# Moving pieces of projection work between windows of an attention pipeline, and taking the low-part subtraction at once instead of one step later, in a two-block transformer kernel on one core

### What does this kernel compute?

```
def hybrid_layer(x, mem, ...):
    h = rms_norm(x, norm_mix_g)
    proj = h @ w_in
    rq, rk, rv, rg, pv, nq, nk, nv, mq = jnp.split(proj, 9, axis=-1)
    ret  = bidirectional_retention(rotary(rq), rotary(rk), rv) ; gated by silu(rg)
    pool = multiscale_pool(pv, pool_w, pool_scale)
    na   = neighbourhood_attention(rms_norm(nq), rms_norm(nk), nv, na_rpb)
    mo   = memory_attention(rms_norm(mq), rms_norm(mk), mv)
    up = einsum('bsnc,ncd->bsnd', [ret, pool, na, mo], w_branch)
    x = x + (sigmoid(h @ w_gate) * up).sum(branches) @ w_out
    return x + swiglu(rms_norm(x, norm_ffn_g))

def second_block(x, mem, positions, ...):
    for layer in range(2):
        x = x + mixers[layer](rms_norm_2(x, ...))   # 0: sliding window + MLA, 1: dilated windows
        x = x + memory_cross_attention(rms_norm_2(x, xn), rms_norm_2(mem, mn), wq, wkv, wo)
        x = x + swiglu(rms_norm_2(x, fn), wg, wu, wd)
    return rms_norm_2(x, final_norm)
```

### Which lines change?

Three parts. In the list of pieces of the first block's attention (`front`) some pieces stand in other windows: (RET, 1, "Cg") goes from window 3 to 4, (na, 1, "Cv") from 5 to 6, (na, 1, "Tv") and (RET, 0, "Cv") stand in window 7 with (RET, 0, "Cp"), and in window 3 the decay table (RET, 1, "D") comes behind (RET, 0, "Ck"). The order of the weight chunks stays as it was. In the second block's first attention the column copy before the chunk of (mla, 2, "Cm") is taken at the end of window 9 instead of window 8; it is the same chunk. And VectorE's `lo` of an attention output, which was kept back (`n.owed`) until behind the next S (in `run`) or behind the next S and N (in `cross_attention`), is now issued at O itself.

```
@@ front
-        [(RET, 0, "X"), (RET, 1, "D"), (RET, 0, "Ck"), (RET, 1, "Cg")],
-        [(RET, 1, "X"), (RET, 1, "Cq")],
-        [(RET, 1, "Ck"), (na, 1, "Cv")],
-        [(na, 1, "Tv"), (RET, 0, "Cv")],
-        [(RET, 0, "Cp")],
+        [(RET, 0, "X"), (RET, 0, "Ck"), (RET, 1, "D")],
+        [(RET, 1, "X"), (RET, 1, "Cg"), (RET, 1, "Cq")],
+        [(RET, 1, "Ck")],
+        [(na, 1, "Cv")],
+        [(na, 1, "Tv"), (RET, 0, "Cv"), (RET, 0, "Cp")],
@@ second
     after = {2: [(LAT, 1, "Ws")], 5: [(mla, 2, "Ws")], 6: [(mla, 1, "Ws")],
-             8: [(mla, 1, "Ws")], 12: [(mla, 1, "Ws")]}
+             9: [(mla, 0, "Ws")], 12: [(mla, 1, "Ws")]}
@@ vector engine, run
-            n.owed = None
-
-            def pay():
-
-                if n.owed:
-                    owed, n.owed = n.owed, None
-                    lo(*owed)
-
             def run(steps):
                 gs = {}
                 for what, ph, p, a in steps:
-                    if what != "S":
-                        pay()
...
-                            n.owed = low, mine, high
-                pay()
+                            lo(low, mine, high)
@@ vector engine, cross_attention
                 for what, k in cross_steps(ph.layer):
                     p, half = divmod(k, 2)
-                    if what not in "SN":
-                        pay()
...
                     elif what == "O":
                         n.take("pv_done")
                         if half:
-                            n.owed = b_lo[:, ph.out + p], po[p % 2][:, :], b_hi[:, ph.out + p]
-                pay()
+                            lo(b_lo[:, ph.out + p], po[p % 2][:, :], b_hi[:, ph.out + p])
```

### What did one profiled run look like?

The page is one execution under the profiler, slowest core; times in us unless marked ns, Lnnn a source line. Parts: engine busy times, 40 slices in busy tenths (PEclk is TensorE's granted clock), DMA queues, the critical chain, the costliest instruction groups (busy, mean ns, idle before and its releaser), DMA issues.

```text
span 2989.4 us, 43163 instructions
## 1 busy us (share of the span) xinstructions
PE 2940.1 (98%) x13960; PEld 2371.0 (79%) x13960; DVE 1344.2 (45%) x2202; ACT 680.2 (23%) x1364; POOL 2176.4 (73%) x3010
## 2 busy tenths in 40 slices
PE   8999999999999999999999999999999999999998
PEld 7768888888877688888888887788887777888886
DVE  6753243122466532552436766522237775431223
ACT  5421111010243211210102444410012333310101
POOL 8557777787875577787889665577778446787875
PEclk9999999999999999999999999999999999999999
DMA  5212223222331222322224222232222112222222
GB/s 189 77 65 92 99 92 113 94 99 99 103 135 66 70 93 99 109 99 99 95 95 144 105 85 68 71 99 92 98 99 99 64 64 85 97 94 99 98 93 92
DMA packets 80903, 285.79 MB, mean 96 GB/s; under 512 B 8720, under 2 KB 9616, under 8 KB 79472
## 3 DMA queue, kind: packets, MB, share of 16 engines
q1 hardware_dynamic: 76432, 266.65, 26.3%
q10 hardware_dynamic: 4320, 17.11, 1.6%
HBM read 279.20 MB, written 4.33 MB: 95 GB/s over the span
## 4 chain that ended last, share of the span: by engine, by line
PE 89%; DVE 8%; ACT 2%; issue 1%; DMA 0%; DVEq 0%; SPq 0%; ACTq 0%
PE pd L722 41%; PE pa L722 40%; PE pd L1015 2%; PE po L1056 1%; PE pa L777 1%; PE pa L1027 1%; DVE t L204 1%; DVE work L200 1%; ACT work L192 1%; DVE pair L204 1%; PE pd L1078 1%; DVE qk L196 1%; DVE qk L204 0%; DVE work L216 0%; PE pa L824 0%
## 5 line engine op out<-in xcount | busy, mean ns | idle before, releaser
L668 POOL TENSOR_TENSOR w_lo<-w_raw,w_hi 128x256 fp32r<-128x256 f32 x2004 | 1542.1, 801 | 41.8
L663 POOL TENSOR_SCALAR w_hi<-w_raw 128x512 fp32r<-128x512 f32 x1002 | 636.1, 654 | 744.0 <-PE pa L722 412.0
L722 PE MATMUL pa<-h_hi,w_hi 128*128 128x512 f32 (+1 forms) x1912 | 753.2, 394 | 4.8 <-DVE t L204 3.5
L722 PE MATMUL pa<-h_hi,w_lo 128*128 128x512 f32 (+1 forms) x1912 | 741.3, 388 | 0.0
L722 PE MATMUL pa<-h_lo,w_hi 128*128 128x512 f32 (+1 forms) x1912 | 741.0, 388 | 0.0
L722 PEld LDWEIGHTS pa<-h_hi,w_hi 128*128 128x128 f32 x1912 | 358.9, 188 | 105.4 <-issue 26.2
L722 PEld LDWEIGHTS pa<-h_hi,w_lo 128*128 128x128 f32 x1912 | 358.9, 188 | 74.1
L722 PEld LDWEIGHTS pa<-h_lo,w_hi 128*128 128x128 f32 x1912 | 359.3, 188 | 73.3 <-issue 2.2
L722 PE MATMUL pd<-b_hi,w_hi 128*128 128x512 f32 x992 | 389.0, 392 | 6.1 <-DVE b_lo L196 2.6
L722 PE MATMUL pd<-b_lo,w_hi 128*128 128x512 f32 x992 | 386.1, 389 | 0.0
L722 PE MATMUL pd<-b_hi,w_lo 128*128 128x512 f32 x992 | 386.1, 389 | 0.0
(11 more groups left out here) (221 smaller groups left out, 3098.5 us busy)
## 6 DMA issues: line engine op xcount, KB each, us to landing
w_raw<-in_w SPq DMA_DIRECT2D x501, 512.0 KB, 3.2
mrg<-in_nabias ACTq DMA_DIRECT2D x2, 2048.0 KB, 10.8
x_res<-in_x SPq DMA_DIRECT2D x8, 256.0 KB, 6.3
mrg<-in_mem ACTq DMA_DIRECT2D x2, 1024.0 KB, 4.8
kept_mem<-m_hi ACTq DMA_DIRECT2D x2, 1024.0 KB, 5.3
out_y<-mrg ACTq DMA_DIRECT2D x8, 256.0 KB, 2.1
mrg<-in_mem SPq DMA_DIRECT2D x1, 1024.0 KB, 8.5
vbuf<-in_count ACTq DMA_DIRECT2D x2, 512.0 KB, 3.5
```

Of the source, the lines that this page charges most:

```text
L663: ins = nc.gpsimd.tensor_scalar(w_hi[:, j, half], raw[:, j % RR, half], 1.0, 1.0, ALU.mult, ALU.mult)
L668: ins = nc.gpsimd.tensor_tensor(w_lo[:, j, part], raw[:, j % RR, part], w_hi[:, j, part].bitcast(F32), ALU.subtract)
L722: ins = mm(out, a, b, start=(first and k == 0 and e == 0), stop=(last and k == k_n - 1 and e == 2))
```

### How fast was the old version?

| | |
|---|---|
| median of 3 runs | 2991.18 us (2991.05 to 2992.46) |
| the profiled execution's own time | 2991.18 us |
| its span in the profile | 2989.4 us |
| TensorE matmul busy | 2940.1 us (98%) |
| VectorE busy | 1344.2 us (45%) |
| ScalarE busy | 680.2 us (23%) |
| GpSimd busy | 2176.4 us (73%) |
| granted TensorE clock, mean | 0.998 |

### What was predicted before the run?

The prediction took TensorE to bound the kernel, its matmuls busy for 2940.1 of 2989.4 us. First block 0, column copy +0.7 and cross-attention +4.5 us summed to about +5 us, giving 2996 us, range 2990 to 3001.

### What happened to the run time?

Run time went up by 0.55%.

The changed kernel takes 3008.52 us in the median (3006.52 to 3012.37, 5 runs) against 2991.61 us (2991.05 to 2994.0, 5 runs): +16.9 us, ratio 1.0055 with a 95% interval of 1.0044 to 1.0066. The profiled execution took 3007.9 us, with a span of 3006.1 us.

What follows compares the result with a forecast made beforehand.

Steps and rivals of the forecast that it cites:

- TensorE gets neither more nor less work, so only its waits can move: Whole kernel: TensorE's matmuls, busy 2940.1 of 2989.4 us, keep the same work; only its short waits on other engines move.
- In the first block a rope's wait of 1.14 us goes, the value transposes' wait stays, sum 0: First block: rope wait (1.14 us) goes, value transposes' wait stays 2 to 4 us; sum 0, -2 to +3 us.
- In the windows with a projection the 0.69 us of the low part hides under 5.4 us of matmuls: Windows with a projection: the low part's 0.69 us hides under 5.4 us of matmuls, with no term in the sum.
- In the cross-attention's bare steps each low part costs 1.5 us, three times, 4.5 us: Cross-attention steps without a projection: maximum about 1.7 us later, 1.5 us each, twice in layer 0, once in 1: +4.5 us.
- The later column copy costs 0.7 us: Second block's first attention, window 9: the copy ends about when TensorE wants the chunk or 1 us after; +0.7 us.

### Why was the prediction wrong: idle time also cost TensorE its clock, and the low part did not hide beside a projection?

The forecast was 2996 us (2990 to 3001) and 62% for no change; the kernel takes 3008.52 us, 16.9 us (0.55%) more. The way, slower, was inside the forecast with 33%; the size was not. Summed by stage in the profiled execution, the 16.7 us are about 5 us of granted clock and 2.7 us of waits in the first block, 2.7 us in the sliding-window attention, 1.8 us at the column copy, 3.8 us in the two cross-attentions, and 0.6 us elsewhere. By edit, the low part taken at once is the dearest: as the only change it made the kernel 13.1 us slower, its own first-block clock loss included, the list of windows alone 7.4 us and the column copy alone 3.2 us. The 5 us are the first block's 7.8 us less the 2.7 us that are left there when useless matmuls fill TensorE's waits and the clock stays up. The low-clock rows give the same by themselves: TensorE worked for 4.8 and 5.5 us of the two stretches of 6.8 us, and at half speed it lost half of that, about 5.2 us (an estimate). Against the forecast's sum of 5.2 us (0 + 0.7 + 4.5), 5.1 us of clock, 2.7 us of waits in the first block, 2.7 us in the sliding-window attention and 1.1 us more at the column copy are too few, and 0.7 us in the cross-attentions too many.

1. *TensorE gets neither more nor less work, so only its waits can move.* This step failed, and it is the largest single part. The matmuls are the same 13960, but they were busy for 2947.1 us instead of 2940.1 us, and 5.0 of these 7.0 us lie in the attention of the first block's two layers, where the granted clock fell from 2.4 to 1.2 GHz for 6.8 us each. TensorE had idled 2.42 us, done 1.1 us of score matmuls and gone idle again when the clock fell, 0.04 us into this second wait in layer 0 and 0.45 us in layer 1; the second wait lasted 2.04 and 1.81 us, and the work behind it ran at half speed. Before the change TensorE idled 1.87 us there at one time and the clock held. That the idle time is the cause, and not the order of the pieces, is shown by filling it: with the new list of windows alone the kernel took 7.4 us more than before, and with the same list and 15 useless matmuls per layer in those two waits it took 0.3 us more. The useless matmuls took no wait off the chain of the data, as the transposes behind them started at the same time (139.33 against 139.51 us); they only kept TensorE active. In the whole changed kernel the granted clock of 138 to 144 us was 0.57, and 1.00 with 16 such matmuls per layer in the two waits. The Trainium skill, in "TensorE: Matmul & The Clock Gate", section "What's actually happening", puts it so: "the default state is throttled, and activity releases the throttle". By that rule useless activity holds the clock as well as useful work does, and these traces agree: 0.57 and 1.00.

2. *In the first block a rope's wait of 1.14 us goes, the value transposes' wait stays, sum 0.* Right for the two waits that it named: the 1.14 us went in both layers, and the transposes of the values waited 2.04 and 1.81 us instead of 1.87 us. Missed was a new wait of 2.42 us one step ahead, of the scores for VectorE's maxima of the window before. With one projection fewer ahead of them, TensorE got to these scores at 135.28 us; VectorE, which works almost without a gap (none over 0.42 us) from 91 to 137 us, had come out of the window's rope only at 134.8 us, then took the low part of 0.69 us, and finished the maxima at 137.55 us. With the new list alone, and so without this low part, the wait was 1.6 us. With the clock kept up by useless matmuls, the changed kernel loses 1.3 and 1.4 us in the two layers, 2.7 us where the forecast had 0 and a bound of +3 us for both.

3. *In the windows with a projection the 0.69 us of the low part hides under 5.4 us of matmuls.* Failed: the term was put at nothing, and it cost 2.7 us in the sliding-window attention. Not the 0.69 us alone was added, but also the wait for the high part: VectorE idled 1.16 us for ScalarE, took the low part, and came to the maxima about 1.9 us after it could have. ScalarE's exponentials came later by that, behind them its copies of the latent values out of PSUM, and TensorE waited 0.64 and 0.30 us for those copies; the next window's transposes waited 1.70 us for VectorE instead of 0.47 us. With the low part at once as the only change, the kernel took 13.1 us more than before, and the same 2.7 us and the same three waits stood in this stage.

4. *In the cross-attention's bare steps each low part costs 1.5 us, three times, 4.5 us.* Right in its mechanism, a little high in size: 2.6 us in layer 0 and 1.2 us in layer 1, 3.8 us in all, or 1.2 to 1.3 us each. VectorE idled 1.56 us and then 1.67 us for the high part in layer 0, and TensorE's transposes then waited for the normalisation, up to 1.76 us at one time in layer 0 and 2.03 us in layer 1.

5. *The later column copy costs 0.7 us.* Mechanism right, size too small: TensorE waited 1.10 us for it, and the stage grew by 1.8 us, also with this as the only change; 1.4 us of that stand at the copy, and 0.4 us at a short wait for a rope ahead of it. The kernel with that change alone took 3.2 us more, with an interval of 0 to 6 us; 3 us of its profiled execution were low clock in another attention, which the edit doesn't touch.

The parts don't add up: 7.4, 13.1 and 3.2 us of the three edits alone are 23.7 us, and together they are 16.9 us. Either of the first two by itself came with a low clock in both layers of the first block, so that loss stands in both; and the 1.5 us that the low part alone cost in the MLA windows and the 1.8 us of the column copy alone make 1.8 us together. Putting back the three windows that make the new wait, with all else changed, still gave 14.3 us more than before: the value transposes then waited 3.15 us at one time, and the clock fell all the same.

Open: why an execution loses the clock in one place and not in another with the same instructions. The transposes of the dilated attention wait 2.37 to 2.39 us in the traces of six kernels, and the clock fell there in two of them; so idle time is what brings the low clock, but not in every execution. It stays open, too, how much of the 16.9 us in the median, beyond the 5 us of the profiled execution, is clock. The changed kernel with useless matmuls in those waits still took 12.4 us more in the median, 2.1 us above its profiled execution. Of 25 runs of the changed kernel on record, the four slowest (3012.05 to 3012.37 us) had a mean granted clock of 0.994 and the ten fastest (3006.01 to 3007.73 us) one of 0.996.

### What carries over to other kernels?

Where TensorE is busy for 98% of the span, a wait can cost more than its length: sum up the idle time that a reordering puts close together, and look at the granted clock of that stretch as well as at the waits. An operation that waits for another engine should stand in the in-order stream behind work that is ready; keeping the low part back until behind the next scores was worth 13 us here, the clock included. A few useless matmuls in a wait that can't be removed are a cheap way to find out whether the clock is what is lost.

### What did the runs show of the hardware?

Two waits of 2.42 and 2.04 us (or 1.62 and 2.47 us) with 1.1 us of matmuls between them, or one of 3.15 us, came with 3.4 or 6.8 us at 1.2 GHz in both layers of every trace that had them unfilled. The fall came between the start of the last wait and 1.4 us behind its end. A single wait of 1.87 us in the same place stood without a fall in both layers of two traces, and one of 2.37 to 2.39 us in the dilated attention with a fall in two of six. What a stretch of 6.8 us cost depended on how much of it TensorE stood idle anyway: 3.0 us in the dilated attention, 2.4 and 2.7 us, by an estimate, where 2.0 and 1.4 us of it fell into a wait (half of the rest). At the low clock the matmuls of 512 columns started 0.43 us apart instead of 0.23 us. Apart from the one at the end of each span, the stretches lasted 3.4 or 6.8 us in every trace. The same kernel seems to have them in different number: the ten runs with only the new list of windows took from 2995.6 to 2999.8 us, at mean clocks of 0.997 and 0.996.
